# Moving the first norm's sums and the small loads in a two-block f32 kernel, and summing each norm's last squares on TensorE

**Profiler page.** The page is one execution under the profiler, slowest core; times in us unless marked ns, Lnnn a source line. Parts: engine busy times, 40 slices in busy tenths (PEclk is TensorE's granted clock), DMA queues, the critical chain, the costliest instruction groups (busy, mean ns, idle before and its releaser), DMA issues.

```text
span 3488.6 us, 50729 instructions
## 1 busy us (share of the span) xinstructions
PE 3329.6 (95%) x20686; PEld 2954.5 (85%) x20686; DVE 2319.2 (66%) x3157; ACT 1611.5 (46%) x2134; POOL 273.0 (8%) x167
## 2 busy tenths in 40 slices
PE   7998879999999988999889999999999999999998
PEld 7997778888888888888779887888888888888887
DVE  4664557754565457799446799888556566666665
ACT  4553446654444444121444444444445444444444
POOL 1000110000000013466000000000000000000001
PEclk8998989999999999999999999999999999999999
DMA  5553135666555554554335565677677767677664
GB/s 179 169 175 111 61 97 183 220 217 204 189 191 187 187 154 144 181 170 162 115 105 169 174 201 185 208 229 230 220 234 252 240 231 235 235 235 234 228 203 145
DMA packets 216433, 653.37 MB, mean 187 GB/s; under 512 B 37446, under 2 KB 56551, under 8 KB 214119
## 3 DMA queue, kind: packets, MB, share of 16 engines
q1 hardware_dynamic: 199736, 629.02, 55.4%
q10 hardware_dynamic: 16464, 21.11, 1.7%
HBM read 605.80 MB, written 44.24 MB: 186 GB/s over the span
## 4 chain that ended last, share of the span: by engine, by line
PE 76%; DVE 16%; ACT 4%; issue 2%; DMA 1%; POOL 0%; ACTq 0%; SPq 0%; DVEq 0%; POOLq 0%
PE psum L507 76%; DVE w_lo L1072 5%; ACT w_hi L1994 2%; ACT mixers L2197 1%; DVE mixers L1604 1%; DVE xs L1604 1%; DVE mixers L1479 1%; DMA raw<-in_w_in 0%; DVE routing L1479 0%; DVE xs L1479 0%; PE psum L511 0%; DVE mixers L1640 0%; DVE routing L1852 0%; DVE mixers L1109 0%; POOL work L2598 0%
## 5 line engine op out<-in xcount | busy, mean ns | idle before, releaser
L507 PE MATMUL psum<-x,w_hi 128*128 128x512 f32 (+1 forms) x7744 | 2143.4, 348 | 84.8 <-DVE w_lo L1072 35.1
L1072 DVE TENSOR_TENSOR w_lo<-raw,w_hi 128x1024 fp32r<-128x1024 f32 x1010 | 1255.7, 1246 | 955.5 <-ACT w_hi L1994 952.2
L1994 ACT ACTIVATE w_hi<-raw 128x1024 fp32r<-128x1024 f32 x1010 | 1066.1, 1058 | 1388.3 <-PE psum L507 1271.5
L507 PE MATMUL psum<-x,w_lo 128*128 128x256 f32 (+1 forms) x5920 | 1675.1, 283 | 0.0
L507 PEld LDWEIGHTS psum<-x,w_hi 128*128 128x128 f32 x7744 | 1355.2, 192 | 292.2 <-DVE w_lo L1072 40.1
L507 PEld LDWEIGHTS psum<-x,w_lo 128*128 128x128 f32 (+1 forms) x5920 | 1133.0, 191 | 0.6
L507 PE MATMUL psum<-expert_hidden,w_hi 128*128 128x512 f32 x1024 | 361.9, 397 | 0.0
L507 PE MATMUL psum<-mlp_hidden,w_hi 128*128 128x512 f32 x1024 | 361.9, 397 | 0.0
L507 PE MATMUL psum<-mlp_hidden,w_lo 128*128 128x256 f32 x1024 | 288.2, 281 | 0.0
L507 PE MATMUL psum<-expert_hidden,w_lo 128*128 128x256 f32 x1024 | 288.2, 281 | 0.0
L507 PEld LDWEIGHTS psum<-mlp_hidden,w_hi 128*128 128x128 f32 x1024 | 192.2, 188 | 47.6
(11 more groups left out here) (327 smaller groups left out, 2318.0 us busy)
## 6 DMA issues: line engine op xcount, KB each, us to landing
raw<-in_mlp_w SPq DMA_DIRECT2D x256, 512.0 KB, 3.7
raw<-in_peer_u SPq DMA_DIRECT2D x256, 512.0 KB, 4.2
raw<-in_peer_v SPq DMA_DIRECT2D x256, 512.0 KB, 4.0
raw<-in_w_in SPq DMA_DIRECT2D x128, 512.0 KB, 4.2
raw<-in_w_out SPq DMA_DIRECT2D x64, 512.0 KB, 3.8
raw<-in_ple_gate SPq DMA_DIRECT2D x32, 512.0 KB, 4.1
raw<-in_wq SPq DMA_DIRECT2D x32, 512.0 KB, 3.6
scratch_gelu<-expert_gelu SPq DMA_DIRECT2D x64, 256.0 KB, 2.5
```

What stands on the lines that cost most here:

```text
L507: return t.matmul(o, l, r, start=start, stop=stop)
L1072: v.tensor_tensor(lo, raw[:, m % SLOTS, 0:units[m][1]], hi.bitcast(F32), ALU.subtract).then_inc(*up(lo_made))
L1994: a.activation(halves_of(m)[0], raw[:, m % SLOTS, 0:units[m][1]], ACT.Copy).then_inc(*up(hi_made))
```

**Starting point.**

| | before |
|---|---|
| median of three runs | 3488.95 us |
| the profiled execution's own time, beside its span | 3490.45 us, 3488.6 us |
| mean granted clock | 0.981 |
| TensorE matmul busy | 3329.6 us (95%) |
| VectorE, ScalarE, GpSimd busy | 2319.2, 1611.5, 273.0 us |
| chain that ended last, by engine | PE 76%, DVE 16%, ACT 4%, DMA 1% |
| the small loads' issue on SyncE | 12.51 to 16.84 us |
| granted clock, 20 to 30 us and 30 to 40 us | 1.00 and 0.52 |
| mean of GpSimd's 36 later additions | 1.53 us |
| first norm's root: mean, square root, reciprocal | 0.42, 0.42, 1.75 us |

**Task.**

```python
def rms_norm(x, g):
    xf = x.astype(jnp.float32)
    y = xf * lax.rsqrt(jnp.mean(xf * xf, axis=-1, keepdims=True) + NORM_EPS)
    return (y * g.astype(jnp.float32)).astype(x.dtype)

a = rms_norm(h, norm_mix_pre[i])
z = a @ w_in[i]
u, g_lru, q, kc, vc, ksel, vsel, kw, vw, gts = jnp.split(z, SPLIT_POINTS, axis=-1)
...
h = h + rms_norm(y @ w_out[i], norm_mix_post[i])
```

**Change tried.** TensorE takes the first norm's sums behind the second pair of output tiles (eight units) instead of the first (four); the roots on ScalarE and VectorE and the eviction of the first pair move with them. The small loads are issued before the ninth unit's load instead of before the fifth's. In all six norms GpSimd makes six additions instead of seven, and TensorE adds the eighth piece of squares itself, with two further products by ones.

```diff
             def sums_of_added(norm):
-                summed[0] += 8
-                t.wait_ge(sq_added, 7 * (norm + 1))
+                summed[0] += 7
+                t.wait_ge(sq_added, 6 * (norm + 1))
                 mm(psum[:, 7, 0:SEQ], ones, sq_total[:, 0:SEQ], True, False)
-                mm(psum[:, 7, 0:SEQ], ones, sq_total[:, SEQ:2 * SEQ], False, True).then_inc(sq_summed, 1)
+                mm(psum[:, 7, 0:SEQ], ones, sq_total[:, SEQ:2 * SEQ], False, False)
+                sums(1, False)
...
             for i, g in enumerate(g_u):
                 gemm(g, x2, AT_N1 if i == 0 else None)
-                if i == 0:
+                if i == 1:
                     t.wait_ge(params_in, 16)
                     sums_of_added(0)
...
-            for i, g in enumerate(g_u):
-                pass_units(g)
-                if i == 0:
-                    root(1, D)
-                v.wait_ge(*end_of(g))
-                times_rstd(u_pad[:, 2 * i:2 * i + 2, 3:], two(whole(g))).then_inc(*up(gemm_dve))
+            def evict_input(i):
+                v.wait_ge(*end_of(g_u[i]))
+                times_rstd(u_pad[:, 2 * i:2 * i + 2, 3:], two(whole(g_u[i]))).then_inc(*up(gemm_dve))
+
+            pass_units(g_u[0])
+            pass_units(g_u[1])
+            root(1, D)
+            evict_input(0)
+            evict_input(1)
+            for i in (2, 3):
+                pass_units(g_u[i])
+                evict_input(i)
...
-                    taken.append((sq_added, 7 * norm + max(of_norm[norm], 1)))
+                    last = of_norm[norm] == 7
+                    taken.append((sq_summed, summed[0] + 1) if last else (sq_added, 6 * norm + max(of_norm[norm], 1)))
...
             for i, g in enumerate(g_u):
                 if i == 0:
                     pass_units(g, squares())
-                    root()
                 else:
                     pass_units(g)
+                if i == 1:
+                    root()
...
-            def add_squares(norm, pairs=range(1, 8)):
+            def add_squares(norm, pairs=range(1, 7)):
...
-            add_squares(3, (5, 6, 7))
+            add_squares(3, (5, 6))
...
-                if n == SLOTS:
+                if n == g_u[2].units[0]:
                     s.dma_start(tab[0:NBUCKET], A["rel_bias"]).then_inc(small_in, 16)
```

**After the run.** The edit hardly moved the run time (-0.49%).

The kernel with the change takes 3473.26 us (median of five runs, 3468.14 to 3474.72), the kernel before 3488.95 us beside it (median of five, 3482.44 to 3500.47). The ratio is 0.9951, with a 95% interval of 0.9937 to 0.9965: 12 to 22 us less. In ten further runs on another occasion the ratio was 0.9964 (0.9949 to 0.9978), 8 to 18 us less; the medians there were 3476.62 and 3484.53 us. A ratio with its interval is an estimate of its own and not the quotient of the two medians, which is 0.9955 here and 0.9977 there.

The account below looks back on a forecast made before the run. The prediction took TensorE to be bound by a wait for the first norm's sums; 10.3 us there and about 3 us at the other norms made 13 us less, 3476 us, range 3463 to 3489.

Parts of the forecast that it names:

- The wait was for the sums and not for work: First projection: TensorE, done with the fourth unit at 26.66 us, is held until 35.92 by GpSimd's additions for the sums.
- The forecast of 10.3 us for this part: First projection: units five to eight end near 38.2 us instead of 50.3, less 1.8 for four products: 10.3 us gained.
- Each move gives its part: First projection: later sums let TensorE go on with units five to eight; moved small loads land the fifth near 23 us.
- The other norms: Later norms: TensorE waited 14.5 us in four places; one addition less, two products more, about 3 us gained.
- the forecast's sum for the first norm: First projection: the sums come after the units in four products instead of two, about 1.8 us.
- 0.6 to 1 us net each: Gain at each waiting norm: an addition of 1.3 to 1.5 us less, two products of about 0.45 us more.
- the 0.9: The one later norm where TensorE did not wait may lose 0.9 us.
- the even share: The four waiting norms were each given the same gain, 0.6 to 1 us, about 3 us together.
- Nothing later hangs on a fixed time: After the first projection: its gain of 10.3 us should reach the kernel's end.
- The way to slower that was feared: Root, two evictions hold VectorE, loads delay units nine and ten; TensorE dry 8 us twice, half-clock restart: 3492 us; slower 0.03.

**Why the prediction was right, and where the measured difference comes from.**

The forecast was 3476 us, 13 us less than 3488.95; measured were 3473.26 us, 15.7 us less, at a ratio of 0.9951 (12 to 22 us less), and in further runs 12.5 us less by the ratio (8 to 18). The main cause is the end of TensorE's wait in the first projection: the first product behind that projection began at 64.2 us instead of 73.7, 9.5 us earlier. In a second pair of executions it was 10.4 us (63.9 against 74.3).

**The wait was for the sums and not for work.** Before, TensorE stood idle 9.27 us from 26.66 us, then took 1.5 us for the sums' two products at half clock (35.92 to 37.41) and ran on at half clock to 40.6 us. After, it ran through to 38.85 us, 0.6 us later than the 38.2 forecast, made twice the products in 1.5 us at full clock (1.8 forecast), and waited 0.28 us once in the ten microseconds behind them. The forecast of 10.3 us for this part met 9.5 and 10.4 us.

**Each move gives its part.** The prediction had the new order give the work and the moved loads bring the fifth unit in time, near 23 us; it landed at 20.3, and its high part was made at 22.64. The order alone gained 7.7 us at the end of the projection, with 2.21 us of waiting left for that unit; the loads alone 2.8 us; both, with GpSimd's seventh addition kept, 10.0 us, close to the sum of the two. The order is the larger part by far. The fifth unit had been 7.0 us later, at 27.3 us, for two reasons: its load was issued 4.6 us later (16.89 for 12.32 us), behind 4.3 us of small-load issues, and it took 10.4 us from issue to landing instead of 8.0, with the small loads on the DMA engines ahead of it. The Trainium skill, "DMA: Bandwidth & Descriptors", section Specifications, gives 512 B as the least transfer for the line rate. The trace agrees: from 24 to 42 us of the kernel after, 2326 of 3196 packets are under 512 B, and while the small loads pass, the engines are busy in nine or more tenths of most slices at 110 to 180 GB/s, against about 400 GB/s a few microseconds later with the weights:

```profile
DMA  9950090189657999999999995999999999873649
GB/s 382 382 200 9 4 341 34 68 282 310 159 118 136 163 140 121 131 176 158 120 161 241 106 187 78 220 309 401 410 401 410 419 428 391 337 291 137 109 155 319
DMA packets 3196, 4.03 MB, mean 224 GB/s; under 512 B 2326, under 2 KB 2487, under 8 KB 3161
```

**The other norms.** The forecast was about 3 us: at each of four norms an addition of 1.3 to 1.5 us less, against two products more of 0.45 us, and perhaps 0.9 us lost where TensorE had not waited. With the 0.45 us for each product, as in the forecast's sum for the first norm, its own terms give 0.4 to 0.6 us for a norm and not "0.6 to 1 us net each", and the 0.9 is not in its 3 us. With this part of the change alone (GpSimd's seventh addition replaced by two products) the kernel took 4.2 us less (0 to 8). The traces show 1.4 us at norm 1, 0.1 to 0.4 at norm 2, about 1 at norm 3, a loss of 0.87 at norm 4, where TensorE had not waited (0.9 was forecast), with 0.4 us won back just ahead of it, and 1.8 at the last: about 4 us. The step that missed is the even share, since only norm 3 lies near it. The prediction charged both new products to every norm that waited. At norms 1, 3 and 5, where TensorE had waited 4.2 to 5.3 us, the total's products now run ahead of the last square, so the new ones add nothing behind it. At norm 3 the mean comes 1.85 us behind the start of the last square instead of 3.46, but ScalarE's square root starts only 1.03 us after the mean, no longer 0.45, so about 1 of the 1.6 us is left: ScalarE's table load of 1.28 us, from 1363.15 us, ends there only at 1364.43. At norm 2 the wait had been 0.79 us only, and the products took that up. The sum came out near because these errors work against each other.

**Nothing later hangs on a fixed time.** This step failed in part. The lead behind the first projection stayed within 0.1 us for 200 us, but what followed depended on where TensorE's clock was halved. One execution of the whole change ran the stretch from the end of the projection to the first transposing products of the attention stage in 250.8 us, with a granted clock of 0.85 from 265 to 300 us, another in 260.9 us, with 0.52 there. The second lost in that stretch what the change had won. It is not tied to the change as a whole: the kernel with only the loads moved shows it as well (0.62, 260.9 us), the kernels with the order alone or with order and loads do not (250.9 and 253.5 us). Nor does the earlier start make it likelier, as far as the runs show: a mean granted clock of 0.979 or less, which the two executions with such a stretch had (0.978 and 0.977), came in 3 of 15 runs of the whole change and in 10 of 44 of the kernel before. With only the loads moved it came in 4 of 10, too few to tell. The Trainium skill, "TensorE: Matmul & The Clock Gate", section Terms, gives the price of a throttled time as that time times (1 - K/N), one half at 1.2 GHz. By it the two clocks of 0.52 and 0.85 would differ by 0.33 of 35 us, an estimate of 11.6 us; the trace shows 10.1. The Trainium skill, "TensorE: Matmul & The Clock Gate", section What's actually happening, also tells of one kernel that ran 6, 11 or 14 matmuls at the lower clock in different runs; the two executions agree in that one program got a half-clock stretch of 34 us in the one and of 10 us in the other.

**The way to slower that was feared** was that the root and two evictions hold VectorE while the small loads delay the ninth and tenth unit. It came near: ScalarE waited 6.09 us for the ninth unit, which landed at 37.6 us and was needed at 40.4. TensorE lost 0.28 us by it.

**The 15.7 us hold more than the change.** Its parts sum to 13 or 14 us, 9.5 to 10.4 us at the start and about 4 us at the other norms, of which about 1 us was lost again between norms 3 and 4, for a reason that stays open. The five runs of the kernel before had a median of 3488.95 us, 31 others 3483.26 and 13 others 3484.53, so its first median lay high. In the execution first profiled, 5.9 us of that are seen: 2.83 us for a unit instead of 2.77 over a part of the expert stage, at full granted clock, which a further execution of the same program did not show.

**What to carry to other kernels.**

A result that scales only the output, like a norm's factor, can be asked for late: put its reduction behind more of the dense engine's own work (eight units instead of four here), and move small loads of short rows away from the first weights, where nothing is in hand yet. The two were worth 7.7 and 2.8 us alone and 10 us together, of a wait of 9.3 us and the half clock after it. Where the tail of a reduction is a chain of additions on a slow engine, the last piece can go to TensorE's accumulation; that paid where TensorE had waited 4.2 to 5.3 us (1.0 to 1.8 us at each norm), hardly where it had waited 0.79 us, and cost 0.4 us net where it had not waited, so it is better decided for each norm.

Before a stage that no edit touches is given a cause, look at one more execution of the same program: here 5.9 and 10 us came and went by themselves, as much as the change was worth.

**What the runs showed of the hardware.**

- The same program can meet a half-clock stretch of TensorE under dense work in one execution (granted 0.52 from 265 to 300 us) and not in another (0.85), at a price of 10.1 us.
- At a granted clock of 1.00, a unit of the expert stage (16 split products) ran at 2.77 us in one execution of a program and at 2.83 us in another, over most of the stretch from 2370 to 2750 us.
- Two f32 products of 128x256 (four records of 128x256) took 1.02 us at full clock and 2.05 us at half.
- Three low parts on VectorE (128x1024 f32 each) took 3.91 us with a GpSimd addition beside them and 3.50 us without it.
- An addition of two 128x512 f32 tiles on GpSimd took from 1.26 to 2.39 us.
